# Two transformer blocks in split fp32: the second operand of the seven-product FFN keeps its sum in SBUF

### Which function is being tuned?

```python
def swiglu_half(h, w1, w3, w2):
    return 0.5 * ((jax.nn.silu(h @ w1) * (h @ w3)) @ w2)

for l in range(DEPTH_2):
    x = x + swiglu_half(rmsnorm(x, g_ffn1[l]), w1_ffn1[l], w3_ffn1[l], w2_ffn1[l])
    ...
    x = x + swiglu_half(rmsnorm(x, g_ffn2[l]), w1_ffn2[l], w3_ffn2[l], w2_ffn2[l])
```

### What does the change do?

S3's sum stays in `sum3` (SBUF), and DVE subtracts S3's low half directly from it. ACT's copy of `sum3` into PSUM bank 3 is dropped, and with it ACT's own wait for the earlier `low3`, ACT's count of events per slab falls from 9 to 8, and DVE's second wait ahead of `low3` goes. POOL may now write `sum3` for a new slab only when DVE's `low3` of the old one is done.

```diff
-N_ACT, N_POOL, N_DVE, N_SNAP, N_POST, N_OP = 9, 6, 5, 3, 4, 6
-ACT_A11, ACT_COPY1, ACT_S3, ACT_COPY3, ACT_S1, ACT_A12, ACT_S2, ACT_A22, ACT_S4 = range(1, N_ACT + 1)
+N_ACT, N_POOL, N_DVE, N_SNAP, N_POST, N_OP = 8, 6, 5, 3, 4, 6
+ACT_A11, ACT_COPY1, ACT_S3, ACT_S1, ACT_A12, ACT_S2, ACT_A22, ACT_S4 = range(1, N_ACT + 1)
@@ seven_split (POOL)
                 pool.wait_ge(raw_loaded[b], 16 * loaded)
-                pool.wait_ge(st_act, earlier(N_ACT, g, ACT_COPY3))
+                pool.wait_ge(st_dve, earlier(N_DVE, g, DVE_LOW_S3))
                 pool.sem_inc(tick, 1)
@@ prepare_second (ACT)
                     high(W_S3, sum3[:], n, free)
-                    act.wait_ge(st_dve, earlier(N_DVE, g, DVE_LOW_S3))
-                    nc.scalar.activation(staged(3), sum3[:], ACT.Copy).then_inc(st_act, 1)
@@ weight_low (DVE)
                     v.wait_ge(st_act, event(N_ACT, g, high))
-                    if o == W_S3:
-                        v.wait_ge(st_act, event(N_ACT, g, ACT_COPY3))
-                    nc.vector.tensor_tensor(operand(wlo, o), staged(src), operand(whi, o).bitcast(F32), ALU.subtract).then_inc(st_dve, 1)
+                    nc.vector.tensor_tensor(operand(wlo, o), sum3[:] if o == W_S3 else staged(src), operand(whi, o).bitcast(F32), ALU.subtract).then_inc(st_dve, 1)
```

### What did one profiled run look like?

One profiled execution on the slowest core, in us unless ns is written; L12 is line 12 of the kernel. 1 busy time (PEld: TensorE's weight loads), 2 busy tenths in 40 slices (PEclk: granted clock), 3 DMA queues, 4 the chain that ended last, 5 costly groups with the idle time before them and its releaser, 6 DMA issues.

```text
span 3021.2 us, 49424 instructions
## 1 busy us (share of the span) xinstructions
PE 2979.9 (99%) x17179; PEld 2584.9 (86%) x17179; DVE 1664.3 (55%) x2214; ACT 1054.0 (35%) x1846; POOL 2073.0 (69%) x1583
## 2 busy tenths in 40 slices
PE   7999999999999999999999999999999999999999
PEld 5878978888889988887889998899888878889987
DVE  5753365888177751364347772567523652477631
ACT  4362153121156620232017650366301320166600
POOL 3614575888778887654777887788876546778874
PEclk9999999999999999999999999999999999999999
DMA  5202262222333333331233333333334313233332
GB/s 220 88 29 63 81 227 70 98 97 82 99 98 98 107 87 107 121 105 64 90 98 98 102 97 96 95 111 98 99 96 132 103 56 98 97 98 97 107 89 83
DMA packets 323098, 300.58 MB, mean 99 GB/s; under 512 B 6652, under 2 KB 316924, under 8 KB 319264
## 3 DMA queue, kind: packets, MB, share of 16 engines
q1 hardware_dynamic: 319056, 290.55, 30.4%
q10 hardware_dynamic: 3920, 8.36, 1.0%
HBM read 292.60 MB, written 2.10 MB: 98 GB/s over the span
## 4 chain that ended last, share of the span: by engine, by line
PE 93%; DVE 2%; POOL 2%; issue 1%; ACT 1%; DMA 1%; SPq 0%; DVEq 0%; POOLq 0%; ACTq 0%
PE pm L2621 17%; PE pm L2622 17%; PE pm L2623 17%; PE pm L2740 7%; PE pm L2742 7%; PE pm L2741 7%; PE pa L2621 2%; PE pa L2623 2%; PE pa L2622 2%; PE pm L2690 1%; PE pm L2691 1%; PE pm L2692 1%; PE pm L2995 1%; DMA modraw<-in_w_mod 1%; PE pa L3038 1%
## 5 line engine op out<-in xcount | busy, mean ns | idle before, releaser
L767 POOL TENSOR_TENSOR wlo<-raw,whi 128x512 fp32r<-128x512 f32 (+1 forms) x784 | 981.0, 1283 | 16.3
L763 POOL TENSOR_SCALAR whi<-raw 128x2048 fp32r<-128x2048 f32 (+1 forms) x196 | 338.0, 1724 | 700.7 <-PE pm L2623 343.9
L2621 PE MATMUL pm<-hh,whi 128*128 128x512 f32 x1128 | 446.7, 396 | 3.9 <-DVE sil L2388 2.2
L2623 PE MATMUL pm<-hh,wlo 128*128 128x512 f32 x1128 | 439.3, 389 | 0.0
L2622 PE MATMUL pm<-hl,whi 128*128 128x512 f32 x1128 | 439.2, 389 | 0.0
L785 POOL TENSOR_TENSOR wlo<-raw,whi 128x512 fp32r<-128x512 f32 x216 | 284.5, 1318 | 87.4 <-ACT whi L1436 70.6
L2621 PE MATMUL pm<-uh,whi 128*128 128x512 f32 x880 | 342.6, 389 | 0.0
L2623 PE MATMUL pm<-uh,wlo 128*128 128x512 f32 x880 | 342.4, 389 | 0.0
L2622 PE MATMUL pm<-ul,whi 128*128 128x512 f32 x880 | 342.3, 389 | 0.0
L2740 PE MATMUL pm<-tsets,whi 128*128 128x256 f32 x1152 | 326.1, 283 | 0.0
L2741 PE MATMUL pm<-tsets,whi 128*128 128x256 f32 x1152 | 326.1, 283 | 0.0
(11 more groups left out here) (543 smaller groups left out, 6606.9 us busy)
## 6 DMA issues: line engine op xcount, KB each, us to landing
raw<-in_w_ffn SPq DMA_DIRECT2D x88, 1024.0 KB, 5.3
raw<-in_w_in SPq DMA_DIRECT2D x61, 1024.0 KB, 5.1
raw<-in_w_ffn SPq DMA_DIRECT2D x64, 704.0 KB, 4.5
raw<-in_w_up SPq DMA_DIRECT2D x22, 1024.0 KB, 5.1
raw<-in_w_out SPq DMA_DIRECT2D x12, 1024.0 KB, 5.1
raw<-in_w_down SPq DMA_DIRECT2D x16, 704.0 KB, 4.5
modbuf<-in_w_mod SPq DMA_DIRECT2D x10, 1024.0 KB, 5.4
modraw<-in_w_mod SPq DMA_DIRECT2D x8, 1024.0 KB, 19.1
```

The costliest lines, as they stand in the source:

```text
L763: nc.gpsimd.tensor_scalar(h, r, 1.0, 1.0, ALU.mult, ALU.mult).then_inc(hi_done, 1)
L767: last = nc.gpsimd.tensor_tensor(o[:, c], r[:, c], h[:, c].bitcast(F32), ALU.subtract)
L2621: nc.tensor.matmul(out, wh, ah, start=start, stop=False)
L2623: return nc.tensor.matmul(out, wl, ah, start=False, stop=stop)
```

### How fast was the old version?

| | |
|---|---|
| median of the runs (lowest) | 3022.03 us (3021.38) |
| profiled execution | 3022.97 us |
| its span, first to last instruction | 3021.2 us |
| PE busy | 2979.9 us, 99% |
| PE weight loads busy | 2584.9 us, 86% |
| POOL busy | 2073.0 us, 69% |
| DVE busy | 1664.3 us, 55% |
| ACT busy | 1054.0 us, 35% |
| mean granted TensorE clock | 0.998 |

### What was expected?

PE, busy 99%, was taken as the bound. Stalls of 9.2 + 2.2 + 2.4 us and 2.0 us of clock sum to 15.8 us, giving 3038.8 us profiled and 3038 forecast (chance 0.80), 8-in-10 range 3028 to 3047.

### Did it help?

New time over old: 1.005, so close to no change.

The changed kernel takes 3036.53 us (median of 6 runs, 3035.83 to 3039.38), the kernel before 3021.36 beside it: a ratio of 1.005, with a 95% interval of 1.0039 to 1.0061. One of the six runs of the kernel before took 4528.97 us and is left out of the ratio. The changed kernel is 15 us slower. That lies within the 2% that were called no change, though it is clear of the noise, since the interval leaves out 1; and it lies inside the forecast range (3028 to 3047, 3038 named). The profiled execution of after took 3039.38 us with a span of 3037.6; the working gave 3038.8 and 3037.0.

The account below looks back on a forecast made before the run.

Parts of the forecast that it names:

- What bounds, and the place to price: PE bounds, busy 99%; price `post_first`, directly behind `low3` on DVE: room 0.41 us in later FFNs, none in the first.
- ACT's copy and POOL's new wait: Dropping 72 copies of 0.59 us off the path gains 0; POOL waiting for `low3` before rewriting `sum3` costs 0.
- later FFNs' first slabs: First slabs of FFNs two to four: `low3` meets POOL and ends 0.81 us later, 2.4 us in all.
- `low3` alone: On DVE, undisturbed by POOL, `low3` reading two SBUF inputs stays at 0.68 us.
- `low3` beside POOL: On DVE, `low3` waits for the POOL operation in progress and ends about 0.56 us after it.
- later FFNs, slabs 2 to 14: Even slabs, FFNs two to four: `post_first` 0.85 us late less 0.41 room, stall 0.44 each, 9.2 us in all.
- first FFN, even slabs: Slabs 2 to 16 of the first FFN: `low3` ends 0.27 us later with no room, 2.2 us in all.
- first FFN's first slab: Earlier S1 on ACT and later `low3` change who goes first three times; bounds -1.5 and +0.9 us, taken as 0.
- clock: Granted clock may fall behind the later FFNs' longer first-slab waits; bounds 0 and 3.9 us, half taken, 2.0.
- The meeting costs nothing: Rival: `low3` needs only SBUF access free beside POOL, or POOL is never in the way; 3022 us, chance 0.10.
- It spreads: Rival: `low3` also holds POOL 0.56 us in each slab, so odd slabs may stall too; 3052 us, chance 0.06.
- POOL's next operation goes first: Rival: POOL's next operation goes before the waiting `low3`, stalling each even slab 1.7 us; 3084 us, chance 0.04.

Follow-up runs that it names:

- the plain delay: The kernel before with a second DVE subtraction of the same size, one input in PSUM, ahead of `low3`, into an unused slot: 3035.06 us, ratio 1.0046.

### Why was the prediction right, and where it was not?

**What bounds, and the place to price.** Right. PE is still busy in 98%, and most of the loss sits at the seventh product, behind `post_first`. That `post_first` and not the low half of S4 ends the wait is shown by the two reorderings, which change nothing but the place of `post_first`. One wait lies elsewhere, at the fifth product of the first FFN's first slab, see below.

**ACT's copy and POOL's new wait.** The copy's removal was costed at nothing "there". In the later FFNs' even slabs that is right: without the copy and with the operand in PSUM there is no stall and no gain. In the later FFNs' first slabs it is wrong by 0.5 us and in slab 2 of the first FFN by 1.2, see below. POOL's new wait costs nothing: no POOL operation appears among those that waited for L2236 in after.

**`low3` alone.** 0.684 us at least, so it stays at 0.68. The Trainium skill ("VectorE: DVE Perf Modes", TRN2 errata) would have an SBUF source 0.065 us shorter, by an estimate from its fixed cycles; the rows do not agree: the least is 684 ns from SBUF and 673 from PSUM in the same trace.

**`low3` beside POOL.** This carried the sum, and it came out as read from the other operations in the earlier trace rows. The operation is held to the end of POOL's and ends 0.54 to 0.55 us behind it (0.56 assumed), it goes ahead of POOL's next one, and that one takes 1.74 instead of 1.30. The Trainium skill ("SBUF — State Buffer", Who interferes with whom) says that the second to issue is blocked to the other's end. The trace agrees, but the whole 0.68 us does not come behind that end. They do not meet in every slab, as the prediction had it: in 25 of the 72 places `low3` is not held and takes 0.69 us at most.

**Term by term**, of the profiled execution:

| term | forecast | measured |
|---|---|---|
| later FFNs, slabs 2 to 14 | 21 x 0.44 = 9.2 | 21 x 0.42 = 8.8 |
| slab 16, odd slabs | 0 | 0 |
| first FFN, even slabs | 8 x 0.27 = 2.2 | 7 x 0.28 + 1.50 = 3.5 |
| later FFNs' first slabs | 3 x 0.81 = 2.4 | 3 x 0.88 = 2.6 |
| first FFN's first slab | 0 | -0.03 |
| clock | half of 3 x 1.3 = 2.0 | 2 x 1.5 = 3.0 |
| sum | 15.8 | 17.9 (the loops grew by 17.35) |

*First FFN, slab 2* is a stall that the prediction did not see: 1.50 us more instead of 0.27. Slabs 4 to 16 show the 0.28. Its rows in after, beside the earlier trace rows:

```profile
911.68 2.17 DVE L2217 TENSOR_TENSOR hid<-sil,ut 128x1024 f32 x1 [0.37 <-DVE ut L2210]
913.78 1.77 DVE L2305 SCALAR_TENSOR_TENSOR x<-x,col,mrstd 128x512 f32 x1
...
917.58 0.91 DVE L2236 TENSOR_TENSOR wlo<-sum,whi 128x512 fp32r<-128x512 f32 x1
918.41 0.42 DVE L2248 TENSOR_TENSOR pm<-pm,snap 128x256 f32<-128x256 f32 x1
...
910.21 1.31 POOL L775 TENSOR_TENSOR sum<-raw 128x512 f32<-128x512 f32 x1 [0.45 <-POOL wlo L785]
911.48 1.29 POOL L780 TENSOR_TENSOR sum<-raw 128x512 f32<-128x512 f32 x1
913.03 1.98 POOL L785 TENSOR_TENSOR wlo<-raw,whi 128x512 fp32r<-128x512 f32 x1 [0.25 <-ACT whi L1436]
```

Before, the product went first and POOL's S1 sum waited for it (2.29 us). Here POOL's S1 sum started 0.20 us ahead of the product; the product was held (2.17, before 1.31), then POOL's low half of A11 (1.98), then the multiply-add (1.77): three held operations in a row. The same slab stalls 1.48 us in the kernel without the copy whose `low3` reads PSUM, with the same order of rows there (2.15, 1.98, 1.78), and 0.58 where the copy is kept and `low3` reads SBUF. So the 1.2 us beyond the 0.28 go with the lost copy, not with the meeting of `low3`: the order of two engines that have no wait between them flipped once. What made POOL earlier just there is not shown.

*Later FFNs' first slabs*: 0.88 against 0.81, but two errors cancel in it. These rows show, of the kernel before, of the one without the copy with `low3` on PSUM, and of after, the first load of the slab, POOL's low half of A22 and its S3 sum:

```profile
1610.02 0.19 PEld L2740 LDWEIGHTS pm<-hh,whi 128*128 128x128 f32 x1
1611.74 1.62 POOL L785 TENSOR_TENSOR wlo<-raw,whi 128x512 fp32r<-128x512 f32 x1 [1.75 <-ACT whi L1436]
1613.88 2.34 POOL L775 TENSOR_TENSOR sum<-raw 128x512 f32<-128x512 f32 x1 [0.52 <-POOL wlo L785]
```

```profile
1608.70 0.19 PEld L2736 LDWEIGHTS pm<-hh,whi 128*128 128x128 f32 x1
1610.42 1.30 POOL L785 TENSOR_TENSOR wlo<-raw,whi 128x512 fp32r<-128x512 f32 x1 [2.28 <-ACT whi L1436]
1612.23 2.15 POOL L775 TENSOR_TENSOR sum<-raw 128x512 f32<-128x512 f32 x1 [0.52 <-DVE wlo L2236]
...
1618.09 0.42 DVE L2248 TENSOR_TENSOR pm<-pm,snap 128x256 f32<-128x256 f32 x1
```

```profile
1610.89 1.75 DVE L2236 TENSOR_TENSOR wlo<-sum,whi 128x512 fp32r<-128x512 f32 x1
1612.56 2.35 DVE L2201 TENSOR_TENSOR tsets<-tdiff,tsets 128x1024 fp32r<-128x1024 f32 x2
...
1622.03 1.48 DVE L2236 TENSOR_TENSOR wlo<-sum,whi 128x512 fp32r<-128x512 f32 x1
1623.43 0.42 DVE L2248 TENSOR_TENSOR pm<-pm,snap 128x256 f32<-128x256 f32 x1
...
1612.63 0.19 PEld L2736 LDWEIGHTS pm<-hh,whi 128*128 128x128 f32 x1
...
1614.35 1.72 POOL L785 TENSOR_TENSOR wlo<-raw,whi 128x512 fp32r<-128x512 f32 x1 [2.26 <-ACT whi L1436]
1616.59 2.35 POOL L775 TENSOR_TENSOR sum<-raw 128x512 f32<-128x512 f32 x1 [0.52 <-POOL wlo L785]
```

From the first load to `post_first` it is 9.90 us before (1619.92 in the earlier trace rows), 9.39 without copy and meeting, and 10.80 after. Without the copy ACT reaches the operands ahead of this slab 0.5 us earlier, DVE's `tsets` pair is over earlier (1.66 us behind the first load instead of 2.19), and POOL's A22 and S3 sum are held less (1.30 and 2.15 instead of 1.62 and 2.34): the gain of 0.51 that the prediction put at 0. In after, `low3` of slab 0 meets POOL too (1.75 us), moves the `tsets` pair back, and POOL is held again (1.72 and 2.35). Of the 10.80 - 9.39 = 1.41 the meeting that the prediction priced costs 1.48 - 0.68 = 0.80; the other 0.61 is lost upstream, where it took 0 and gave 0.56 as the upper bound. So the priced term was right, and the two that were put at nothing were -0.51 and +0.61. That they cancel is luck.

*First FFN's first slab*: the sum is unchanged, 3.28 against 3.31, but 1.06 of it is a new stall at the fifth product. It is the meeting ahead of the first slab that the prediction named and put at 0: `low3` of slab 0 takes 1.14 us, and the `tsets` pair behind it is held longer (3.82 in the earlier trace rows):

```profile
884.10 4.56 DVE L2201 TENSOR_TENSOR tsets<-tdiff,tsets 128x1024 fp32r<-128x1024 f32 x2
```

So `low2` of slab 0, for which the fifth product waits, ends 6.88 us behind the slab's first load instead of 5.66. This stall is in all four kernels whose `low3` reads SBUF (1.03 to 1.55) and in none of the others, and moving `post_first` ahead does not remove it: not quite all of the price stands behind `post_first`. The seventh product then stalls 1.09 less, so the forecast of 0 came out by luck. Its clock loss stayed (0.70 granted from 895.50 to 899.50).

*Clock*: the half of 3 x 1.3 was to be 2.0; two of three fell, at 1.5 each. The runs of after lie in two clusters, four at 3035.8 to 3036.6 and two, the profiled one among them, at 3039.2 to 3039.4 with a mean clock of 0.997 instead of 0.998 to 0.999. That fits two falls more or less; only the profiled execution shows its falls, so for the others it is argued. It would also say why the median lies 1.4 us below the forecast while the profiled execution lies 0.6 above its own.

**The rivals.** "The meeting costs nothing" is refuted by the kernel with the copy kept. It is true only where nobody waits behind the operation, as for `low2`. "It spreads" is refuted: POOL's busy time rose by 28 us, but no odd slab stalls. In seven odd slabs of the second FFN `low3` is held as well (1.66 to 1.68 us), and the cover that the prediction counted there takes it in. "POOL's next operation goes first" is refuted by the row of 1.74.

### What carries over to other kernels?

A copy into PSUM can pay though nobody waits for it: it keeps the reader's second operand out of SBUF, and so keeps a DVE operation from being held by POOL. Price such a change by what stands behind the held operation and not by the operation: the same meeting cost 15 us ahead of the addition that PE waits for and nothing that could be measured behind it. And where an addition gates PE, look first whether it can go further ahead in its engine's order, best into a gap that its engine waits out anyway: here that gained more (9 us in the kernel before, about 23 in the changed one) than the change itself cost or saved.

### What did the runs show that was not expected?

The length of PE's wait does not alone decide whether the granted clock falls from its level of 2.4 GHz to that of 1.2 GHz behind it. Behind the first slab's wait of the three later FFNs it fell in none of three at 1.70 us (before), in one of three at 2.30 (the plain delay), in two of three at 2.59 (after) and in two of three at 2.94 (copy kept). The waits of one trace are alike to 0.01 us, and so is the work ahead of them by the code. The granted clock over 6 us behind the wait was 0.72 where it fell and 1.00 where it did not. A fall cost about 1.5 us in the later FFNs (186.96 against 188.46 us in after's loops). In the first FFN, too, it fell behind 2.22 us in after and not behind 2.20 with the copy kept, with another stall at the fifth product ahead of each (1.06 and 1.55). What tells the cases apart is open.

The other point is how one early start can chain: in slab 2 of the first FFN, a POOL sum that began 0.20 us ahead of a DVE product cost PE some 1.2 us, since each held operation then met the next one of the other engine.
